# mLSTM values, head norms and gates with tokens on the partitions

## The edit

The score tiles become the stationary operand and the values, with a column of ones behind each head's 128, the moving one, so that numerator and denominator come with the tokens on the partitions. The denominator is then 8 columns for a pair, the floor comes from small transposes, the norm is a reduction along the free axis, the gates' projection is laid out by tokens, and the outputs are transposed back. A pair takes six phases, and `A_RATE` is dealt anew.

```diff
-A_PAIRS, A_PHASES = A_HEADS // 2, 5
-A_RATE = [6, 9, 7, 7, 15, 7, 9, 7, 7, 16, 7, 9, 7, 7, 13, 6, 9, 7, 7, 14, 6, 5, 5]
+A_PAIRS, A_PHASES = A_HEADS // 2, 6
+A_RATE = [6, 7, 7, 7, 7, 10] * 4 + [9, 7]
...
-        av = at("av", 16, [P, A_HEADS, TT, P])
+        av = at("av", 16, [P, A_HEADS, TT, A_DV + 1])
...
# ScalarE
                     if j == 0 and p >= 1:
+                        act.wait_ge(a_ss, p)
+                        nc.scalar.activation(hss[:, :], hss[:, :], ACT.Ln, bias=eps[:, 1:2]).then_inc(a_ln, 1)
+                        nc.scalar.activation(hss[:, :], hss[:, :], ACT.Identity, scale=-0.5).then_inc(a_t, 1)
+                        for i in range(2 * TT):
+                            nc.scalar.activation(hq[:, i, :], og[:, 2 * p - 2 + i // TT, i % TT, :], ACT.Exp,
+                                                 bias=hss[:, i:i + 1]).then_inc(a_f, 1)
...
+                    if j == 1 and p >= 1:
+                        for a in range(2):
+                            act.wait_ge(a_yt, e + 1)
+                            nc.scalar.activation(ygh[:, e, :], psum[:, 4 + a, :], ACT.Identity,
+                                                 scale=gains[:, GHEAD + e:GHEAD + e + 1]).then_inc(a_hi, 1)
-                            nc.scalar.activation(dn[:, a, :], psum[:, 7 - 2 * a, :], ACT.Abs).then_inc(a_abs, 1)
-                            nc.scalar.activation(dn[:, a, :], dn[:, a, :], ACT.Ln).then_inc(a_lnd, 1)
-                            nc.scalar.activation(dn[:, a, :], dn[:, a, :], ACT.Exp, scale=-1.0).then_inc(a_r, 1)
+                    if j == 5:
+                        act.wait_ge(a_pv, p + 1)
+                        nc.scalar.activation(den[...], psum[:, 4:8, A_DV:2 * A_DV + 2:A_DV + 1], ACT.Abs)
+                        nc.scalar.activation(hq[:, :, :], hs[:, :, :], ACT.Square).then_inc(a_sq, 1)
...
# VectorE, phase 5
+                        vec.tensor_tensor(den, den, emt[:, 2 * p:2 * p + 2, :], ALU.max)
+                        vec.reciprocal(den[:, :], den[:, :]).then_inc(a_r, 1)
+                        vec.tensor_tensor(hs, numer, den.to_broadcast([P, 4, 2, A_DV]), ALU.mult).then_inc(a_hs, 1)
+                        vec.tensor_reduce(hss[:, :], hq[:, :, :], mybir.AxisListType.X, ALU.add).then_inc(a_ss, 1)
...
# TensorE
-                                mm(psum[:, 6 + a, :], selr[:, 2 * p + a, :], gnx[:, :], start=True, stop=True)
...
-                                for t in range(TT):
-                                    mm(psum[:, 6 - 2 * a, t * P:S], av[:, 2 * p + a, t, :], pt[:, a, t, 0:S - t * P], ...)
-                                for t in range(TT):
-                                    last = mm(psum[:, 7 - 2 * a, t * P:S], ones[:, :], pt[:, a, t, 0:S - t * P], ...)
+                                for i in range(TT):
+                                    c = (A_DV + 1) * (i % 2)
+                                    for t in range(i + 1):
+                                        last = mm(psum[:, 4 + 2 * a + i // 2, c:c + A_DV + 1],
+                                                  pt[:, a, t, (i - t) * P:(i - t + 1) * P], av[:, 2 * p + a, t, :],
+                                                  start=(t == 0), stop=(t == i))
+                            last.then_inc(a_pv, 1)
-                            mm(psum[:, 5 - a, :], ones[:, :], hq[:, a, :], start=True, stop=True).then_inc(a_ss, 1)
+                    if j == 1 and p >= 1:
+                        pe.wait_ge(a_y, p)
+                        for a in range(2):
+                            for i in range(TT):
+                                last = nc.tensor.transpose(psum[:, 4 + a, i * P:(i + 1) * P], hs[:, TT * a + i, :],
+                                                           ident[:, :])
+                            last.then_inc(a_yt, 1)
+                        if j == 2:
+                            if p >= 1:
+                                pe.wait_ge(a_lo, 2 * p)
+                            scores(0)
...
# gate blocks: products over tokens, as the value blocks
-                if s.kind == "tokens":
+                if s.kind in ("tokens", "gate"):
```

More of the change, by code:

```diff
@@ L93, in plan @@
         s += DT if x.kind in ("residual", "down", "store") else 0
-        x.units = 16 if x.kind == "tokens" else 2 * x.kt
+        x.units = 16 if x.kind in ("tokens", "gate") else 2 * x.kt
     for x, y in zip(order, order[1:] + [None]):
@@ L223, in build @@
         qk = at("qk", 0, [P, DT, S])
-        av = at("av", 16, [P, A_HEADS, TT, P])
-        og = at("og", 32, [P, DT, S])
-        ygh = at("ygh", 32, [P, DT, S], F32R)
+        av = at("av", 16, [P, A_HEADS, TT, A_DV + 1])
+        og = at("og", 32.5, [P, A_HEADS, TT, A_DV])
+        ygh = at("ygh", 32.5, [P, DT, S], F32R)
         ygl = at("ygl", 16, [P, DT, S], F32R)
-        pt = at("pt", 48, [P, 2, 4, S])
-        hs = at("hs", 64, [P, 2, S])
-        hq = at("hq", 68, [P, 2, S])
+        pt = at("pt", 48.5, [P, 2, 4, S])
+        hs = at("hs", 64.5, [P, 2 * TT, A_DV])
+        hq = at("hq", 68.5, [P, 2 * TT, A_DV])
         wg = at("wg", 73, [P, DT, 16])
@@ L241, in build @@
         gm = at("gm", 86, [40, S])
-        gn = at("gn", 88, [40, S])
+        gn = at("gn", 88, [A_HEADS, S])
         sel = at("sel", 90, [40, A_HEADS, P])
@@ L245, in build @@
         gmx = at("gmx", 98, [40, S], F32R)
[L246 to L249, removed]
+        emt = at("emt", 100, [P, A_HEADS, TT])
+        den = at("den", 100.25, [P, 2 * TT])
+        hss = at("hss", 100.5, [P, 2 * TT])
+        otmp = at("otmp", 80, [P, TT, 2 * P])
+        bpt = at("bpt", 48, [P, 2, 4, S])
         bk = at("bk", 0, [P, DT, S])
@@ L304, in build @@
         o_step, o_ready = sem("o_step"), sem("o_ready")
[L305 to L309, removed]
+        a_gm, a_s, a_d, a_mask, a_p = (sem(n) for n in ("a_gm", "a_s", "a_d", "a_mask", "a_p"))
+        a_pv, a_abs, a_max, a_r, a_hs, a_sq, a_ss, a_ln, a_t, a_f, a_y, a_yt, a_hi, a_lo = (
+            sem(n) for n in ("a_pv", "a_abs", "a_max", "a_r", "a_hs", "a_sq", "a_ss", "a_ln", "a_t", "a_f",
+                             "a_y", "a_yt", "a_hi", "a_lo"))
         s_done, s_biased, s_exp, s_inv, s_prob = (sem(n) for n in ("s_done", "s_biased", "s_exp", "s_inv", "s_prob"))
@@ L530, in _ @@
             nc.gpsimd.memset(gm[:, :], 0.0).then_inc(const, 1)
-            nc.gpsimd.memset(gn[:, :], 0.0).then_inc(const, 1)
+            pool.wait_ge(const, 14)
+            nc.gpsimd.memset(av[:, :, :, A_DV:A_DV + 1], 1.0).then_inc(const, 1)
             for g in range(A_HEADS * TT):
@@ L659, in gate_logarithm @@
                 c = int(blocks[b].name[3])
-                z = og[:, 2 * c:2 * c + 2, :]
+                z = og[:, 2 * c:2 * c + 2].rearrange("p h t n -> p (h t n)")
+                tmp = otmp[:, :, :].rearrange("p t n -> p (t n)")
                 act.wait_ge(block_out, b + 1)
-                act.wait_ge(g_step, 11)
+                act.wait_ge(g_step, 10)
                 act.wait_ge(o_ready, c)
-                nc.scalar.activation(otmp[:, :, :], z, ACT.Abs).then_inc(o_step, 1)
+                nc.scalar.activation(tmp, z, ACT.Abs).then_inc(o_step, 1)
                 act.wait_ge(o_step, 3 * c + 1)
-                nc.scalar.activation(otmp[:, :, :], otmp[:, :, :], ACT.Exp, scale=-1.0).then_inc(o_step, 1)
+                nc.scalar.activation(tmp, tmp, ACT.Exp, scale=-1.0).then_inc(o_step, 1)
                 act.wait_ge(o_step, 3 * c + 2)
-                nc.scalar.activation(otmp[:, :, :], otmp[:, :, :], ACT.Ln, bias=1.0).then_inc(o_step, 1)
+                nc.scalar.activation(tmp, tmp, ACT.Ln, bias=1.0).then_inc(o_step, 1)
             def attention_a():
@@ L686, in attention_a @@
                 nc.scalar.copy(gmx[:, :], gm[:, :]).then_inc(g_act, 1)
-                nc.scalar.copy(gnx[:, :], gn[:, :]).then_inc(g_act, 1)
                 act.wait_ge(u_t, 1)
-                nc.scalar.copy(ut[:, :, :], psum[:, 6, 0:TT * A_HEADS].rearrange("p (t h) -> p t h", t=TT)
-                               ).then_inc(u_ready, 1)
-                act.wait_ge(u_ready, 1)
+                turned = psum[:, 6, 0:2 * TT * A_HEADS].rearrange("p (w t h) -> p w t h", w=2, t=TT)
+                nc.scalar.copy(ut[:, :, :], turned[:, 0]).then_inc(u_ready, 1)
+                nc.scalar.activation(emt[:, :, :].rearrange("p h t -> p t h"), turned[:, 1], ACT.Exp).then_inc(u_ready, 1)
+                act.wait_ge(u_ready, 2)
                 for b in a_stream.splits(-1):
@@ L695, in attention_a @@
                     p, j = divmod(s, A_PHASES)
-                    if j == 0 and p < A_PAIRS:
[L697 to L715, removed]
+                    if j == 0 and p >= 1:
+                        act.wait_ge(a_ss, p)
+                        nc.scalar.activation(hss[:, :], hss[:, :], ACT.Ln, bias=eps[:, 1:2]).then_inc(a_ln, 1)
+                        act.wait_ge(a_ln, p)
+                        nc.scalar.activation(hss[:, :], hss[:, :], ACT.Identity, scale=-0.5).then_inc(a_t, 1)
```

(106 more changed lines are left out.)

18 lines of the change are left out of this document (5 added, 13 removed).

## What the kernel has to compute

```
s   = einsum(q, k) * D                    # D = exp(logD - m), causal
num = einsum(s, v);  den = sum(s)
h   = num / max(|den|, exp(-m))
h   = h * rsqrt(mean(h*h over the head's 128) + eps) * g_head
h   = sigmoid(o_pre) * h;   out = h @ w_out
```

## The kernel as it stood

| | |
|---|---|
| median of 3 | 2100.87 us (2100.31 to 2101.47) |
| profiled execution | 2098.9 us, span 2097.2 us |
| TensorE (PE) busy | 2020.0 us, 96% of the span |
| VectorE (DVE) busy | 1072.9 us |
| ScalarE (ACT) busy | 732.7 us |
| head pairs of the mLSTM stage | from about 67 us to about 257 us of the span |

### One profiled run, no edit

How to read it: one execution, slowest core, us unless ns; L and a number is a source line. 1 busy time by engine, 2 the same in 40 slices (tenths; PEclk the granted TensorE clock), 3 DMA queues, 4 the chain that set the end, 5 groups by cost and what they waited for, 6 DMA issues and landing times.

```text
span 2097.2 us, 24349 instructions
## 1 busy us (share of the span) xinstructions
PE 2020.0 (96%) x9435; PEld 1596.2 (76%) x9435; DVE 1072.9 (51%) x1432; ACT 732.7 (35%) x1030; POOL 37.7 (2%) x64
## 2 busy tenths in 40 slices
PE   7999989999999999989999998999999969999998
PEld 5867768888888777668888887766768848888887
DVE  4444565534555444465534557666545565543544
ACT  4444442222233344342222233344433333222222
POOL 1000000000000000000000001000000000000000
PEclk9999999999999999999999999999999989999999
DMA  3211133333324322033333335113222313333322
GB/s 126 81 60 51 41 92 104 86 109 101 93 75 133 101 81 66 31 105 100 85 100 97 92 88 136 60 61 78 58 81 81 100 40 100 95 90 95 100 80 80
DMA packets 297974, 180.15 MB, mean 86 GB/s; under 512 B 22295, under 2 KB 294784, under 8 KB 297896
## 3 DMA queue, kind: packets, MB, share of 16 engines
q1 hardware_dynamic: 297880, 179.08, 29.8%
q10 hardware_dynamic: 16, 0.02, 0.0%
HBM read 176.85 MB, written 2.20 MB: 85 GB/s over the span
## 4 chain that ended last, share of the span: by engine, by line
PE 89%; DVE 6%; ACT 3%; issue 2%; SPq 0%; DMA 0%; DVEq 0%; ACTq 0%
PE psum L1410 27%; PE psum L1412 26%; PE psum L1411 26%; PE psum L1639 2%; DVE wl L915 1%; PE psum L1592 1%; PE psum L1670 1%; PE psum L1601 1%; PE psum L1566 1%; PE psum L1563 1%; PE psum L1614 1%; PE psum L1647 1%; PE psum L1652 1%; ACT wh L566 1%; DVE ss L924 1%
## 5 line engine op out<-in xcount | busy, mean ns | idle before, releaser
L915 DVE TENSOR_TENSOR wl<-stage,wh 128x2048 fp32r<-128x2048 f32 (+3 forms) x182 | 367.6, 2020 | 125.3 <-ACT wh L566 124.5
L566 ACT CAST wh<-stage 128x2048 fp32r<-128x2048 f32 (+3 forms) x182 | 307.1, 1688 | 214.0 <-PE psum L1412 207.4
L1410 PE MATMUL psum<-xl,wh 128*128 128x512 f32 x800 | 327.5, 409 | 11.5 <-DVE xl L930 9.3
L1410 PE MATMUL psum<-x2l,wh 128*128 128x512 f32 x768 | 304.6, 397 | 12.0 <-DVE wl L915 12.0
L1412 PE MATMUL psum<-xh,wh 128*128 128x512 f32 x800 | 313.7, 392 | 0.0
L1411 PE MATMUL psum<-xh,wl 128*128 128x512 f32 x800 | 313.3, 392 | 0.0
L1411 PE MATMUL psum<-x2h,wl 128*128 128x512 f32 x768 | 300.8, 392 | 0.0
L1412 PE MATMUL psum<-x2h,wh 128*128 128x512 f32 x768 | 300.6, 391 | 0.0
L1410 PE MATMUL psum<-hidl,wh 128*128 128x512 f32 x528 | 205.8, 390 | 2.6 <-DVE wl L915 2.6
L1410 PEld LDWEIGHTS psum<-xl,wh 128*128 128x128 f32 x800 | 151.2, 189 | 72.6 <-issue 35.6
L1411 PE MATMUL psum<-hidh,wl 128*128 128x512 f32 x528 | 205.4, 389 | 0.0
(11 more groups left out here) (270 smaller groups left out, 2579.4 us busy)
## 6 DMA issues: line engine op xcount, KB each, us to landing
stage<-in_ffn_w_gate_dram SPq DMA_DIRECT2D x44, 512.0 KB, 4.0
stage<-in_ffn_w_up_dram SPq DMA_DIRECT2D x44, 512.0 KB, 5.3
stage<-in_w_in_dram SPq DMA_DIRECT2D x40, 512.0 KB, 4.0
stage<-in_a_w_in_dram SPq DMA_DIRECT2D x24, 512.0 KB, 4.8
stage<-in_ffn_w_down_dram SPq DMA_DIRECT2D x32, 384.0 KB, 3.8
stage<-in_w_gate_dram SPq DMA_DIRECT2D x22, 512.0 KB, 4.0
stage<-in_w_up_dram SPq DMA_DIRECT2D x22, 512.0 KB, 5.2
stage<-in_ffn_w_down_dram SPq DMA_DIRECT2D x32, 320.0 KB, 3.8
```

Source lines behind the costliest of these rows:

```text
L566: nc.scalar.copy(wh[:, par, 0:n], stage[:, par, 0:n]).then_inc(w_hi, 1)
L915: vec.tensor_tensor(wl[:, par, 0:n], stage[:, par, 0:n], wh[:, par, 0:n].bitcast(F32), ALU.subtract).then_inc(w_lo, 1)
L1410: mm(out, a_hi, b_lo, start=start, stop=False)
```

## Expected

The prediction took TensorE to bound the mLSTM stage: 24.1 us removed less 5.5 us added is about 19 us less, with 4 us given back by the longer chain. So 2100.9 - 19 + 4 gives about 2086 us, range 2080 to 2093.

## Timing with the edit

Run time went down by 1.1%.

| | before | after |
|---|---|---|
| median | 2101.17 us (2100.31 to 2103.6, 4 runs) | 2078.51 us (2077.33 to 2079.41, 4 runs) |
| profiled execution, span | 2098.9 us, 2097.2 us | 2077.7 us, 2076.0 us |
| TensorE busy | 2020.0 us | 2001.6 us |
| ScalarE, VectorE busy | 732.7, 1072.9 us | 714.1, 1067.6 us |

The ratio is 0.9894 (95% interval 0.9882 to 0.9905): 22.7 us faster.

The account below looks back on a forecast made before the run.

Parts of the forecast that it names:

- The direction: Whole kernel: faster by over 0.2% with chance 0.92, within 0.2% 0.05, slower 0.03.
- the bound: mLSTM stage: TensorE sets the end, its split waits are 4.3 us, and removed TensorE work comes out one for one.
- the sum on TensorE: mLSTM stage: removed 24.1 us less added 5.5 us, about 19 us less TensorE work.
- what the longer chain gives back: Between head pairs: next scores wait for a longer chain, costing about 1 to 1.5 us per pair, 4 us in all.
- Values and denominators: mLSTM products: 4.32 us per head becomes 2.4 us, 1.92 us less per head, 15.4 us for eight.
- Norm sums: Head norm on TensorE: eight sums of 512 columns at 0.86 us go, 6.9 us less.
- floor broadcasts: Floor on TensorE: eight broadcasts at 0.23 us go, 1.8 us less.
- transposes: mLSTM outputs on TensorE: 32 added transposes at 0.11 us, 3.5 us more.
- Token-major gates: Gate projection: 96 products at 0.12 us instead of 48 at 0.23 us, 0.5 us more per block, 2 us for four.

## Afterwards

### Why the prediction was wrong

The main cause of the 22.7 us is work taken from TensorE in a stage that it bounds, about 20 us, and on top of it the end of three waits on a late weight split, which had cost about 5 us. The direction, the bound and the sum on TensorE held; the step that failed was what the longer chain gives back.

- **TensorE sets the end of the stage, and its work comes out one for one.** Right. The stage went from 258.1 us to 232.5 us. With the denominator's products alone left out of the kernel before (3.9 us of work a pair), the stage was 14.3 us shorter and no wait was new or longer.
- **Values and denominators, 15.4 us less.** Nearly right: a pair went from 8.64 us to 4.47 us, 16.7 us over four pairs. The forecast used 0.12 us for a record, the trace shows 0.112 us.
- **Norm sums (7 us) and floor broadcasts (1.8 us) gone, transposes 3.5 us more.** The transposes measured 0.87 us per pair, 3.5 us. With the norm sums alone cut to 8 columns in the kernel before, the stage got only 3.6 us shorter where 5.2 us of work went, because the waits on the split grew from 4.3 to 6.0 us. That they are worth their full 6.9 us once the waits are gone is taken from their pace; it wasn't measured alone. Nor were the floor's 1.8 us.
- **Token-major gates, 2 us more.** Right: with the gates projected as before, the stage of the kernel after was 1.8 us shorter.
- **The longer chain between two pairs (divide, norm, gates, transposes, halves, then the next scores) gives back 4 us in new waits.** This is the step that failed, by size and by sign. The forecast left the present 4.3 us of waits where they were and added 4 us. The trace after has no wait on a split in the stream, and the scores had 2.9 us to spare behind the transposed outputs. The chain has more links, but its first half runs straight on. Before, the norm's sum was a product that TensorE's program reached at the start of the next pair (111.8 us) although its input was ready at 105, and VectorE, in order, held the weight split (ready at 106.75) behind it until 116.3. With the sum as a VectorE reduction that half is done at 108.2.
- **What made the waits is shown for the kernel before.** With nothing changed but VectorE's order in the first phase of a pair, evictions and split ahead of the step that waits for the norm's logarithm, all three waits vanished, and the time fell by 6.6 us (ratio 0.9968, 0.9956 to 0.998), 5.7 us of it in the stage. With nothing changed but where the blocks end in the first two pairs, two of three vanished, and it fell by 4.8 us, 3.6 us of it in the stage.
- **What removed them in the kernel after isn't separated.** The change does three things at once: it takes the norm's sum from TensorE, it gives the step behind the logarithm to ScalarE, so that VectorE has nothing of the norm ahead of the split in that phase (which was enough in the kernel before), and it deals the units anew. TensorE isn't out of the chain: behind the last pair VectorE stood idle for 5.56 us for the transposed outputs with a split ready behind them, which ran at 237.9 and not at 231.5, and TensorE, which still had work, didn't wait. Which of the three would have been enough alone wasn't tried in the new kernel.

The sum, from measured pieces and, for the norm sums (6.9) and the floor (1.8), from their pace: 16.7 + 6.9 + 1.8 - 1.8 - 3.5 = 20.1 us of work and 4.7 us of waits (4.3 on the split and 0.9 on the first floor row before, 0.5 after) make 24.8 of the 25.6 us of the stage. The rest, 0.8 us, isn't settled; the granted clock over the last 50 us of the stage was 0.93 after (225 to 274 us) and 0.90 before (250 to 300 us), which may be part of it. The forecast's 19 us stand against these 20.1 us. Its 4 us to be given back stand against 4.7 us gained: this is the error, nearly 9 us. It was made smaller by what the profile after lost outside the stage, 2.1 us in front of the third block and 2.9 us in the output: the forecast came nearer to the measured time than its account of the stage earned.

Those two losses are not explained by the change. Both came again in a second profile of the kernel after. But a version of the old kernel that differs only in the dealing of units had them too (19.1 us and 12.0 us, against 17.0 and 10.2 us), with a profiled execution 3.3 us above that kernel's median, and so had the old kernel without the denominator's products (19.0 and 11.9 us). Whether the new kernel meets them more often than the old one stays open.

### What to carry to other kernels

In a stage that one engine bounds, look at each wait that is there now and ask what stands in front of the late instruction in its engine's program. In the kernel before, a reduction that passed through the bounding engine made all that stood behind its reader on VectorE wait for TensorE's program, short as the reduction is (0.86 us a head). Moving what is ready ahead of such an instruction is the cheap test: here it alone gave 6.6 us. A change that takes such a link out, or orders the helper's work anew, can be worth the waits too, beside the work. And a longer chain costs nothing while it starts at once and ends before its reader: compare its end with the reader's start, not its length with the old one.

### What the runs showed of the hardware

**One 128x512 VectorE multiply, 0.69 us or 4.34 us.** In the kernel after, the multiply of two SBUF tiles started 0.25 us behind a GpSimd operation of 4.05 us and ended 0.54 us behind it (1271.49 against 1270.95 us); the multiply just ahead of it, with an operand in PSUM, took 0.69 us although GpSimd began while it ran. In the kernel before, GpSimd's operation began 0.17 us behind the multiply, which kept its 0.69 us, and the copy behind it took 4.30 us; in the kernel after that copy took 0.41 us. With the gates by features GpSimd began 1.8 us ahead of the multiply, which then took 2.85 us and ended 0.56 us behind it. GpSimd's operation, released by a transfer, began 6.06 us behind the norm sum before and 5.64 us after; this 0.4 us chose which VectorE operation was held up, and with it 2.1 us of the time. The Trainium skill's page "SBUF — State Buffer", section "SBUF: two separate sides", says that VectorE and GpSimd share one pair of ports as an exclusive lock, held for a whole instruction, and that a VectorE operation with two SBUF inputs needs it against a GpSimd operation that reads SBUF; the trace agrees, with 4.34 us against 0.69 us.

**The granted clock at the end.** The same 40 records of TensorE (8 small products and 32 transposes) ran at a mean granted clock of 0.99 in the kernel before, 0.68 in the old kernel with the units dealt otherwise, 0.78 in the new one with the gates by features, and 0.63 and 0.65 in two profiles of the kernel after, between the 2.4 GHz and the 1.2 GHz level. In all of them TensorE had stood still for 2.17 us ahead of them, while the last norm was summed. The output took 10.2, 12.0, 10.4, 13.1 and 13.1 us. The Trainium skill's page "TensorE: Matmul & The Clock Gate", section "What's actually happening", says that the clock knows two levels only. The figures here are means over 10 to 13 us and fit a change from one level to the other on the way; they can't show more.

**Small products in plain float32 cost hardly more per column.** Records of 129 columns, each with a new stationary tile, follow one another every 0.112 us, 0.87 ns a column; the records of 128 to 512 columns of before took 2.16 us for 2560 columns, 0.84 ns a column.
